# Two transformer blocks on one core: a 16-column product turned to the feature side, x read after the first modulation weights, sums in two pieces

### Which function is being tuned?

```python
def adaln_sublayer(x, m, f, ln_g, ln_b):
    shift, scale, gate = m[:, None, 0], m[:, None, 1], m[:, None, 2]
    y = f(x * (1 + scale) + shift)
    return layer_norm(DEEPNORM_ALPHA * x + (1 + gate) * y, ln_g, ln_b)

def hybrid_mixer(u, pos, w_in, w_out, conv_w, a_log, dt_bias, norm_g):
    a_q, a_k, a_v, i_q, i_k, i_w, b_qkv, b_a, b_b, b_z = jnp.split(u @ w_in, EVEN_SPLITS, axis=-1)
    out_a = dsa_attention(heads(a_q, A_HEADS), heads(a_k, A_HEADS), heads(a_v, A_HEADS),
                          heads(i_q, IDX_HEADS), i_k, i_w, pos)
    out_b = gdn_mixer(b_qkv, b_a, b_b, b_z, conv_w, a_log, dt_bias, norm_g)
    return jnp.concatenate([out_a.astype(u.dtype), out_b], axis=-1) @ w_out

def gdn_mixer(qkv, a, b, z, conv_w, a_log, dt_bias, norm_g):
    qkv = jax.nn.silu(causal_depthwise_conv(qkv, conv_w))
    q, k, v = jnp.split(qkv.astype(jnp.float32), 3, axis=-1)
    q = l2_normalize(q.reshape(bsz, seq, B_HEADS, B_HEAD_DIM))
    k = l2_normalize(k.reshape(bsz, seq, B_HEADS, B_HEAD_DIM))
    g = -jnp.exp(a_log.astype(jnp.float32)) * jax.nn.softplus(a.astype(jnp.float32) + dt_bias.astype(jnp.float32))
    beta = jax.nn.sigmoid(b.astype(jnp.float32))
    ...

def hybrid_mixer_2(...):
    ...
    g_a, g_b, g_c = jnp.split(jax.nn.sigmoid(merge), N_BRANCH, axis=-1)
    z = g_a * (o_moba @ w_branch_moba) + g_b * (o_nsa @ w_branch_nsa) + g_c * (o_gla @ w_branch_gla)
    return z @ w_out
```

### Which lines change?

- Hybrid mixer: the 16-column product keeps its 16 weight columns stationary and streams 256 tokens into a 16x256 tile; VectorE copies it to `smT`, TensorE turns it back in two transposes, VectorE copies it to `sm`. The modulation sum "b" comes between the product and the transposes. In the delta chain on ScalarE a `yield` lies between the logarithms and the exponentials, and conv2's four SiLUs come together at its end.
- Opening: x is read after the first two sets of modulation weights; its first two feature tiles are turned after the first modulation product and the other six after the first modulation sum. In the first group ScalarE and VectorE split one weight unit ahead of the first modulated input and two behind it, and the position tables of VectorE come after that group.
- MLA: the inverse root mean squares are made for each half of the tokens, with one power instruction of two columns each.
- Second block: the third branch's gate product and sum are made in two column halves of 512, and a transpose waits for its half only.
- Last sublayer: the second half of the tokens is finished, added and stored in two column halves.

```diff
--- before.py
+++ after.py
@@ -524,12 +524,13 @@
-def pe_final(pe, M, tag, hT, ready, nk, src, emptied, late=LATE, at=0, beside=None):
+def pe_final(pe, M, tag, hT, ready, nk, src, emptied, late=LATE, at=0, beside=None, halves=False):
     banks = [fill(pe, M, at + b, *emptied(b // 2)) for b in range(4)]
-    def products(t, k, v):
+    def products(t, k, v, halves=(0, 1)):
         pe.each(*ready(k, t))
-        for c in range(2):
+        for c in halves:
             last = mm3(pe, banks[2 * t + c], hT[:, k, t * P:(t + 1) * P], v[:, 0, c * 512:c * 512 + 512], k == 0,
@@ -547,8 +548,12 @@
             beside(k)
+    if halves:
+        for uid, k, v in held:
+            last = products(1, k, v, (0,))
+        last.then_inc(*pe.ev("yh", tag))
     for uid, k, v in held:
-        products(1, k, v).then_inc(*pe.ev("used", uid))
+        products(1, k, v, (1,) if halves else (0, 1)).then_inc(*pe.ev("used", uid))
     M.uid[tag, "y"] = uid
@@ -1138,14 +1143,15 @@
 def pe_open(pe, M):
-    pe.wait_ge(*pe.on("ld_x"))
-    for j in range(4):
+    def turn(j):
         bank = fill(pe, M, j, ("x_turned", j))
+        pe.wait_ge(*pe.on("ld_x"))
         for k in range(2):
...
         last.then_inc(*pe.ev("x_tr", j))
     for q in range(5):
@@ -1162,6 +1168,8 @@
             pe_open_chunk(pe, M, 1, q - 1)
+        else:
+            turn(0)
         if q < 4:
@@ -1170,6 +1178,9 @@
             pe_open_chunk(pe, M, 2, q - 1)
+        else:
+            for j in range(1, 4):
+                turn(j)
     pe.wait_ge(*pe.on("ld_con2"))
@@ -1197,24 +1208,35 @@
+def act_x_turned(act, M, j):
+    act.wait_ge(*act.on("x_tr", j))
+    act.activation(x_turned(M)[:, 2 * j:2 * j + 2, :], M.bank(j).rearrange("p (k s) -> p k s", s=S),
+                   ACT.Copy).then_inc(*act.ev("x_turned", j))
 def act_open(act, M):
-    for j in range(4):
-        act.wait_ge(*act.on("x_tr", j))
-        act.activation(x_turned(M)[:, 2 * j:2 * j + 2, :], M.bank(j).rearrange("p (k s) -> p k s", s=S),
-                       ACT.Copy).then_inc(*act.ev("x_turned", j))
     _, sv = first_bias(M)
...
         act.activation(both_sums(M), M.bank(7), ACT.Copy).then_inc(*act.ev("mod_ms", 4 + q))
-        act_unit(act, M, OPEN - 1)
+        if q:
+            act_unit(act, M, OPEN - 1)
+        else:
+            act_x_turned(act, M, 0)
+            act_unit(act, M, 1)
         act.wait_ge(*act.on("mod_fix", 4 + q))
...
                            bias=sv[:, 0, k:k + 1]).then_inc(*act.ev("u_hi", -1, k))
-        act_unit(act, M, 1)
+        if q:
+            act_unit(act, M, 1)
+        else:
+            for j in range(1, 4):
+                act_x_turned(act, M, j)
+            act_unit(act, M, OPEN - 1)
         if q == 1:
@@ -1223,11 +1245,14 @@
         ks, u = slice(2 * q, 2 * q + 2), open_u(M, q)
-        dve_unit(dve, M, OPEN - 1)
+        if q:
+            dve_unit(dve, M, OPEN - 1)
         dve.wait_ge(*dve.on("first_b"))
...
             *dve.ev("mod_fix", 4 + q))
+        if not q:
+            dve_unit(dve, M, 1)
         dve.wait_ge(*dve.on("mod_fix", 4 + q))
@@ -1239,15 +1264,20 @@
         dve.tt(M.uT.lo[:, ks, :], u, M.uT.hi[:, ks, :].bitcast(F32), ALU.subtract).then_inc(*dve.ev("u_lo", -1, q))
-        dve_unit(dve, M, 1)
+        if q:
+            dve_unit(dve, M, 1)
+        else:
+            dve_unit(dve, M, OPEN - 1)
+            dve_positions(dve, M)
     dve.wait_ge(*dve.on("ld_con2"))
...
 def sp_open(sp, M):
-    sp.dma(M.x[:, :, :], M.A["x"].rearrange("b (t p) d -> p (b t) d", p=P)).then_inc(*sp.dv("ld_x"))
     for q in range(4):
...
         sp_mod(sp, M, 4 + q)
+        if q == 0:
+            sp.dma(M.x[:, :, :], M.A["x"].rearrange("b (t p) d -> p (b t) d", p=P)).then_inc(*sp.dv("ld_x"))
         sp_units(sp, M, OPEN)
@@ -1689,6 +1719,7 @@
         self.v = self.cv[:, 8:12, :].rearrange("p a s -> p (a s)").rearrange("p (t d) -> p t d", t=T)
+        self.smT = flat(self.KD[0])[0:16, 0:S]
         self.out = self.whole.rearrange("p t h d -> p t (h d)")
@@ -1748,10 +1779,8 @@
     pe_feat(pe, M, "conv1", w[:, :, 2632:3144], 512, uT, ready, lambda i: ("conv", i + 4))
-    pe_front_mod(pe, M, "b")
     pe.back.append(pe_delta(pe, M, H))
-    pe_tok(pe, M, "sm", None, 0, 16, uT, KD, ready, lambda t: ("pj_dve", "sm", t),
-           [(w[:, :, 2112:2120], 0, 8), (w[:, :, 3656:3664], 8, 16)])
+    pe_small(pe, M, H)
     pe.back.append(pe_decays(pe))
@@ -1779,6 +1808,27 @@
+def pe_small(pe, M, H):
+    w = H.w
+    (uid, v), = pe_units(pe, M, KD, 16, "b", (w[:, :, 2112:2120], 0, 8), (w[:, :, 3656:3664], 8, 16))
+    M.uid["sm"] = uid
+    bank = next_bank(pe, M, ("pj_dve", "smT"))
+    pe.wait_ge(*pe.on("lo", uid))
+    for k in range(KD):
+        last = mm3(pe, bank[0:16, 0:S], v[:, k, :], M.uT[:, k, :], k == 0, k == KD - 1)
+        if k == KD // 2 - 1:
+            pe.tick()
+    last.then_inc(*pe.ev("used", uid))
+    pe.tick()
+    pe_front_mod(pe, M, "b")
+    bank = next_bank(pe, M, ("pj_dve", "sm"))
+    pe.wait_ge(*pe.on("pj_dve", "smT"))
+    for t in range(T):
+        last = tr(pe, M, bank[:, 16 * t:16 * t + 16], H.smT[:, t * P:(t + 1) * P])
+    last.then_inc(*pe.ev("sm_tr"))
 def pe_front_mod(pe, M, place):
@@ -1837,7 +1887,7 @@
-def act_conv(act, M, H, tag, i0, keep_last):
+def act_conv(act, M, H, tag, i0, keep_last, silu=True):
@@ -1846,12 +1896,13 @@
                        scale=H.cw[:, 36 + i:37 + i]).then_inc(*act.ev("conv_own", i))
-        if i:
+        if i and silu:
             act_silu(act, H, i - 1)
...
     if not keep_last:
-        act_silu(act, H, i)
+        for i in range(i0, i + 1):
+            act_silu(act, H, i)
@@ -1908,14 +1959,14 @@
     act_conv(act, M, H, "conv1", 4, False)
+    act.back.append(act_delta(act, M, H))
+    for _ in range(2):
+        bank_of(act)
+        act.tick()
+    act_unit(act, M)
     act_mod(act, M, 6)
-    act.back.append(act_delta(act, M, H))
-    banks = [bank_of(act) for _ in range(T)]
-    tok_units(act, M, KD, 16, act_unit)
-    act.tick()
-    act_unit(act, M)
     act.back.append(blank(3))
-    act_conv(act, M, H, "conv2", 8, False)
+    act_conv(act, M, H, "conv2", 8, False, False)
     act.flags.add("conv_done")
@@ -1964,16 +2015,16 @@
     dve_conv(dve, M, H, "conv1", 4)
-    dve_front_mod(dve, M)
     dve.back.append(dve_delta(dve, M, H))
-    banks = [bank_of(dve) for _ in range(T)]
-    tok_units(dve, M, KD, 16, dve_unit)
-    for t in range(T):
-        dve.wait_ge(*tok_made(dve, M, "sm", t))
-        dve.copy(H.sm[:, t, :], M.bank(banks[t])[:, 0:16]).then_inc(*dve.ev("pj_dve", "sm", t))
+    dve.tick()
+    dve.wait_ge(*dve.on("used", M.uid["sm"]))
+    dve.copy(H.smT, M.bank(bank_of(dve))[0:16, 0:S]).then_inc(*dve.ev("pj_dve", "smT"))
     dve.tick()
     dve_unit(dve, M)
-    dve.wait_ge(*dve.on("pj_dve", "sm", 1))
+    dve_front_mod(dve, M)
+    dve.wait_ge(*dve.on("sm_tr"))
+    dve.copy(H.sm, M.bank(bank_of(dve))[:, 0:32].rearrange("p (t n) -> p t n", t=T)).then_inc(*dve.ev("pj_dve", "sm"))
+    dve.wait_ge(*dve.on("pj_dve", "sm"))
     dve.ts(H.iw, H.sm[:, :, 0:8], 8.0 ** -0.5, None, ALU.mult).then_inc(*dve.ev("pj_dve", "iw"))
@@ -2021,7 +2072,7 @@
     pool.back.append(pool_delta(pool, M, H))
-    ticks(2 * len(tok_rows(KD, 16)))
+    ticks(2)
     pool.back.append(pool_decays(pool, M, H))
@@ -2067,7 +2118,7 @@
     act.activation(H.par[:, 0:4], H.par[:, 0:4], ACT.Exp)
-    act.wait_ge(*act.on("pj_dve", "sm", 1))
+    act.wait_ge(*act.on("pj_dve", "sm"))
     act.activation(H.be, H.sm[:, :, 12:16], ACT.Exp, scale=-1.0).then_inc(*act.ev("decay_act", "be"))
@@ -2222,10 +2273,11 @@
         act.activation(H.sqs[i], H.sqs[i], ACT.Ln).then_inc(*act.ev(q, "ln", i))
+    yield
     for i in range(4):
...
         act.activation(H.sqs[i], H.sqs[i], ACT.Exp, scale=-0.5).then_inc(*act.ev(q, "rs", i))
-    yield from blank(3)
+    yield from blank(2)
     while not {"g_set", "conv_done"} <= act.flags:
@@ -2693,8 +2745,9 @@
     dve_mod(dve, M)
-    dve.each(dve.on("ld_mg", 0), dve.on("ld_mg", 1), dve.on("mla_p", "rs"))
-    for t in range(T):
+    dve.each(dve.on("ld_mg", 0), dve.on("ld_mg", 1))
+    for t in range(T):
+        dve.wait_ge(*dve.on("mla_p", "rs", t))
         dve.stt(L.cb[:, t, 0:384], L.cb[:, t, 0:384], L.ss[:, t, 0:1], L.gb[:, 0:384], ALU.mult, ALU.mult)
@@ -2749,15 +2802,16 @@
     L, q = Mla(M), "mla_p"
-    pool.wait_ge(*pool.on("mla_v", "ss", 1))
-    pool.ts(L.ss[:, :, 0], L.ss[:, :, 0], 1.0 / 384, 1e-6, ALU.mult, ALU.add)
-    pool.ts(L.ss[:, :, 1], L.ss[:, :, 1], 1.0 / 256, 1e-6, ALU.mult, ALU.add).then_inc(*pool.step(q))
-    pool.wait_ge(*pool.prev(q))
-    h = M.neghalf.broadcast_to([P, T])
-    pool.tt(L.ss[:, :, 0], L.ss[:, :, 0], h, ALU.pow)
-    pool.tt(L.ss[:, :, 1], L.ss[:, :, 1], h, ALU.pow).then_inc(*pool.ev(q, "rs"))
+    for t in range(T):
+        r = L.ss[:, t, 0:2]
+        pool.wait_ge(*pool.on("mla_v", "ss", t))
+        pool.ts(L.ss[:, t, 0:1], L.ss[:, t, 0:1], 1.0 / 384, 1e-6, ALU.mult, ALU.add)
```

(46 more changed lines are left out.)

### What does the profiler show before the change?

One profiled execution on the slowest core, in us unless ns is written; L12 is line 12 of the kernel. 1 busy time (PEld: TensorE's weight loads), 2 busy tenths in 40 slices (PEclk: granted clock), 3 DMA queues, 4 the chain that ended last, 5 costly groups with the idle time before them and its releaser, 6 DMA issues.

```text
span 2281.5 us, 30473 instructions
## 1 busy us (share of the span) xinstructions
PE 2143.8 (94%) x12400; PEld 1763.9 (77%) x12400; DVE 1379.3 (60%) x1992; ACT 996.5 (44%) x1567; POOL 251.8 (11%) x288
## 2 busy tenths in 40 slices
PE   7999889989999999978999989999999989998999
PEld 5777777867777777766767867777899877777997
DVE  4544767757555644665755555757666556666673
ACT  3443453324443544435443434434555335344552
POOL 0000200012000200022210021320000112400000
PEclk9999989999999999989999999999999999999999
DMA  9776753437776776653656645235566553454664
GB/s 321 258 259 232 194 159 93 133 102 253 243 240 215 253 243 216 215 188 121 199 186 197 204 129 128 84 112 165 163 182 188 158 149 93 130 157 138 186 188 135
DMA packets 374380, 411.08 MB, mean 180 GB/s; under 512 B 27511, under 2 KB 319707, under 8 KB 374240
## 3 DMA queue, kind: packets, MB, share of 16 engines
q1 hardware_dynamic: 367392, 388.37, 55.1%
q0 software_dynamic: 6848, 20.76, 3.0%
HBM read 406.45 MB, written 2.62 MB: 179 GB/s over the span
## 4 chain that ended last, share of the span: by engine, by line
PE 79%; DVE 9%; ACT 5%; issue 2%; DMA 2%; POOL 2%; SPq 1%; DVEq 0%; POOLq 0%; ACTq 0%
PE ps L171 76%; PE ps L174 3%; DVE arena L180 2%; ACT whi L177 2%; DVE wlo L180 1%; ACT arena L177 1%; DMA raw<-in_ffn_w_up 1%; DVE arena L192 1%; DVE tmp L180 1%; DVE small L198 1%; ACT uh L177 1%; DVE tmp L192 1%; SPq L222 1%; ACT L177 1%; POOL x L180 0%
## 5 line engine op out<-in xcount | busy, mean ns | idle before, releaser
L180 DVE TENSOR_TENSOR wlo<-raw,whi 128x1024 fp32r<-128x1024 f32 (+1 forms) x592 | 722.1, 1241 | 445.6 <-ACT whi L177 442.8
L177 ACT ACTIVATE whi<-raw 128x1024 fp32r<-128x1024 f32 (+1 forms) x592 | 606.8, 1049 | 311.6 <-DMA raw<-in_w_up 82.2
L171 PE MATMUL ps<-whi,uh 128*128 128x512 f32 (+1 forms) x1298 | 533.4, 411 | 25.3 <-DVE wlo L180 6.7
L171 PE MATMUL ps<-wlo,uh 128*128 128x512 f32 (+1 forms) x1298 | 513.7, 396 | 0.0
L171 PE MATMUL ps<-whi,ul 128*128 128x512 f32 (+1 forms) x1298 | 416.4, 396 | 0.0
L171 PE MATMUL ps<-whi,arena_r 128*128 128x512 f32 x1184 | 371.8, 392 | 3.5 <-DVE arena_r L180 2.5
L171 PEld LDWEIGHTS ps<-whi,uh 128*128 128x128 f32 x1298 | 249.0, 192 | 108.5 <-issue 38.3
L171 PE MATMUL ps<-uh,whi 128*128 128x256 f32 x984 | 285.8, 290 | 12.2 <-DVE arena L192 9.3
L171 PEld LDWEIGHTS ps<-whi,ul 128*128 128x128 f32 x1298 | 247.5, 191 | 57.5
L171 PEld LDWEIGHTS ps<-wlo,uh 128*128 128x128 f32 x1298 | 249.5, 192 | 51.1
L171 PE MATMUL ps<-ul,whi 128*128 128x256 f32 x984 | 281.5, 286 | 0.0
(11 more groups left out here) (218 smaller groups left out, 1807.8 us busy)
## 6 DMA issues: line engine op xcount, KB each, us to landing
arena<-in_mod_w SPq DMA_DIRECT2D x62, 1024.0 KB, 6.9
raw<-in_w_in SPq DMA_DIRECT2D x90, 512.0 KB, 3.7
raw<-in_ffn_w_gate SPq DMA_DIRECT2D x176, 256.0 KB, 4.0
raw<-in_ffn_w_up SPq DMA_DIRECT2D x176, 256.0 KB, 4.7
raw<-in_ffn_w_down SPq DMA_DIRECT2D x88, 512.0 KB, 4.0
raw<-in_w_up SPq DMA_DIRECT2D x88, 512.0 KB, 4.0
raw<-in_w_down SPq DMA_DIRECT2D x44, 512.0 KB, 3.5
raw<-in_hyb_w_in SPq DMA_DIRECT2D x32, 512.0 KB, 4.8
```

The source lines that it names most:

```text
L171: return Nothing() if self.raw is None else self.raw.matmul(out, l, r, start=start, stop=stop)
L177: return Nothing() if self.raw is None else self.raw.activation(out, src, func, **kw)
L180: return Nothing() if self.raw is None else self.raw.tensor_tensor(out, a, b, op)
```

### How fast was the old version?

| what | value |
|---|---|
| median of 3 runs | 2287.6 us (2284.26 to 2295.67) |
| profiled execution: its own time | 2283.36 us |
| span of its profile | 2281.5 us |
| TensorE (PE) busy | 2143.8 us, 94% |
| VectorE (DVE) busy | 1379.3 us, 60% |
| ScalarE (ACT) busy | 996.5 us, 44% |
| GpSimd (POOL) busy | 251.8 us, 11% |
| mean granted TensorE clock | 0.971 of full speed |
| DMA, mean over the span | 180 GB/s |
| chain that ended last | PE 79%, DVE 9%, ACT 5%, issue 2%, DMA 2%, POOL 2% |

### Faster or slower?

New time over old: 0.9916, so faster.

| | median | runs | ratio to before, 95% interval |
|---|---|---|---|
| before | 2285.32 us | 6 | |
| after | 2267.5 us (2260.21 to 2274.85) | 6 | 0.9916 [0.9889, 0.9942] |

Between the medians the kernel became faster by 17.8 us, 0.78%; the ratio compares the means and gives 0.84%. The profiled execution took 2266.78 us with a span of 2265.0 us, 16.5 us less than the span before. Lines of its page: the span, TensorE's busy time and the shares of the chain that ended last.

A forecast was written before the change was run, and what follows sets the result against it. TensorE is busy for most of the span, so only shortening its work or its waits counts. Terms of minus 7 (hybrid), 1, 1.5, 1.5 and 0.8 were summed to minus 12 us, from 2287.6 to 2275.5 us; range 2268 to 2284 us.

The forecast's parts named there:

- The 16-column product with its clock: Hybrid mixer: 24 matmuls of about 3 us plus two transposes replace 6.8 us, minus 3.5; about 1.5 more if clock holds.
- the rival that the narrow weights would keep it low: Hybrid mixer: narrow weights also keep TensorE's clock low; with two other effects 2289 us; no chance of its own given.
- TensorE's wait for ScalarE behind it: Hybrid mixer, before VectorE's taps: splitting ScalarE's block and postponing conv2's SiLUs saves 2.5 of 6.42 us idle.
- the number of table loads would hardly fall: Hybrid mixer, ScalarE's block of exponentials and logarithms: loads of 1.28 us stay nearly as many; no separate gain given.
- MLA: MLA norm: two powers of 1.40 us halve and half of the normalization moves ahead of them, minus 1.5 us.
- Opening: Kernel start: one weight unit fewer ahead of the first product, at 21.83 us after 3.32 us idle, gives perhaps 1 us.
- Gate sums: Both mixers' gate sums: the split lets half of 1.94 us of transposes run before the last sum, twice, minus 1.5 us.
- Last output: Kernel end: half of the 1.23 us addition and some of the store go, minus 0.8 us.

### Why was the prediction wrong?

It expected faster by 12 us, 2275.5 us within 2268 to 2284 us; measured were 17.8 us and 2267.5 us, half a microsecond under the range. The direction and the first cause were right; two terms of the sum were too small, one of them because a line of the diff was passed over, and two smaller ones were too large. The prediction's parts for the hybrid mixer, 3.5, 1.5 and 2.5 us, make 7.5 us, where it went on with 7.

The main cause of the gain is the hybrid mixer's part, the product on the feature side together with ScalarE's split block: with it alone the kernel took 2275.24 us against 2284.86 us before, ratio 0.9953 [0.9937, 0.9968], and with all the rest but without it 2279.72 us, ratio 0.9973 [0.9958, 0.9987].

- **The 16-column product with its clock: 5 us predicted, 5.2 us measured. Right.** Before, 48 matmuls that stream 16 columns took 6.8 us; on the feature side 24 that stream 256 columns take 2.8 us. The granted clock had fallen to half, 1.2 GHz, under the former, was 0.50 from 298 to 302 us and 0.70 from 302 to 306 us, and so slowed conv2's first matmuls too (starts 0.21 us apart instead of 0.12 us for some 17 of them, about 1.6 us by these rows, as the 1.5 us counted); after the change it is 1.00 from 286 to 314 us, so the rival that the narrow weights would keep it low did not come.
- **TensorE's wait for ScalarE behind it: 2.5 us counted, 4.7 us measured. This term was mis-sized.** The stretch fell from 38.5 us to 33.9 us. The prediction counted only 2.5 us of the wait of 6.42 us and nothing beside it. After the change TensorE waits 2.56 us there and 0.50 us once more, 3.4 us less: conv2's evacuations come 11.7 and 16.5 us behind the decays' first matmul, where it was 15.5 and 18.5 us. The granted clock was also lower before (0.50 from 322 to 326 us, never below 0.77 in that stretch after); that this makes up the other 1.3 us is not shown. That the number of table loads would hardly fall was right: five before and five after, 1.28 us each. Their place decides. With the logarithms and exponentials in one block the stretch took 38.6 us with five loads, with SiLUs between the evacuations 38.4 us with six, and with both 38.2 us with five: each of the two puts a table load, and what runs behind it, ahead of one of two evacuations, and only both edits free the pair. The Trainium skill states under "ScalarE activation tables: per-element evaluation and per-set limits", section "What a function is on this engine", that two functions of different sets are one load of 1283 ns apart; the 1.28 us rows agree.
- **MLA: 1.5 us predicted, 4.5 us measured. Here a step was missing.** The norm by halves, which the prediction spoke of, gave 1.8 us; TensorE's wait ahead of the transposes behind it fell from 3.59 to 2.28 us. The other 2.7 us come from a line that neither the prediction nor the list of the change names: the same hunk of the diff moves x's update on GpSimd (`pool_x`) ahead of the modulation bias. Before, the update ran from 998.27 to 1009.9 us beside the rotations of the first queries. The timeline of DVE before shows the split and the rotations there, that of POOL two operations of the update, and that of PE the wait:

```profile
1001.61 2.69 DVE L180 TENSOR_TENSOR wlo<-raw,whi 128x1024 fp32r<-128x1024 f32 x1 [3.14 <-ACT whi L177]
...
1007.57 3.58 DVE L180 TENSOR_TENSOR arena<-arena,small 128x256 f32<-128x256 f32 x4
```

```profile
1000.81 2.40 POOL L180 TENSOR_TENSOR x<-tmp,lngb 128x1024 f32<-128x1024 f32 x1
1003.18 3.38 POOL L180 TENSOR_TENSOR tmp<-tmp,lngb 128x1024 f32<-128x1024 f32 x1
```

```profile
1012.90 0.77 PE L171 MATMUL ps<-whi,uh 128*128 128x512 f32 x1 [4.50 <-ACT arena L177]
```

In these rows the two engines take turns. The split starts while GpSimd's operation of 2.40 us runs, which ends at 1003.21 us, and it ends at 1004.30 us, 1.1 us later, where it usually takes 1.23 us in all; GpSimd's next operation takes 3.38 us, for it starts inside the split. Of the four rotation operations only the first is long, 2.58 us, and it ends 0.3 us after GpSimd's last; the others take 0.41 us each.

After the change the update runs from 968.86 us, beside weight splits that TensorE does not wait for, and the rotations are free of it. DVE and PE after:

```profile
968.70 7.30 DVE L180 TENSOR_TENSOR wlo<-raw,whi 128x1024 fp32r<-128x1024 f32 x3
...
993.80 1.43 DVE L180 TENSOR_TENSOR arena<-arena,small 128x256 f32<-128x256 f32 x4
```

```profile
996.98 0.47 PE L171 MATMUL ps<-whi,uh 128*128 128x512 f32 x1 [0.88 <-ACT arena L177]
```

The three splits take 7.30 us instead of 2.95 us, and TensorE has no wait there; the four rotation operations take 1.43 us instead of 3.58 us, and TensorE waits 0.88 us instead of 4.50 us. With the update alone put back late the wait was 4.52 us again, and the stretch to the first turned queries 37.2 us instead of 33.9 us. Up to the next feed-forward's first product the difference of the means is 2.7 us, and that single kernel took only 0.7 us more than the changed one: the attention behind it took 97.2 to 100.9 us, with the update early or late, so how much of the 3.3 us reaches the end is less sure than that it arises here. The Trainium skill says in "SBUF — State Buffer", section "Who interferes with whom", that a VectorE instruction with two SBUF inputs contends with a GpSimd instruction that reads SBUF, and one with at most one SBUF input does not. The trace agrees: the split, which has two, took 2.69 us instead of 1.23 us, and copies from PSUM in the same stretch kept their time (0.74 us for two, 0.75 us elsewhere).
- **Opening: 1 us predicted, nothing measured.** The prediction counted an earlier first product as a gain. The first product starts 1.7 us earlier, but the second group then waits 1.5 us because VectorE's position operations now stand ahead of it. With these operations put first again the third group began 1.9 us earlier and met the DMA of its modulation weights, a wait of 1.6 us. Up to the mixer the kernels take 249.1 us in the mean (248.7 to 249.7), with and without the change of the opening, and already at a product that starts at 114.4 us in the profile before the means are 114.2 and 114.0 us. The step that failed is that an earlier first product counts: the second group waited for VectorE, and with VectorE out of the way the third waited for its weights. What paces the groups in the kernel before was not tried.
- **Gate sums: 1.5 us predicted, 0.4 us measured by the means, and most of that not by the edit.** The prediction let half of eight transposes of 1.94 us run before the last sum, in both mixers. These 1.94 us held a lowered clock: the granted clock was 0.60 from 1588 to 1592 us, and the eight transposes just ahead of them took 1.06 us. With only the 16-column product changed, and the gate sums whole, the second eight took 1.06 us too, at a granted clock of 1.00:

```profile
1582.13 1.06 PE L174 MATMUL ps<-con,mb 128*128 128x128 f32 x8 [1.45 <-DVE mb L180]
```

That kernel's first mixer took 91.0 us, the changed kernel's 91.2 us and that of the profile before 92.3 us. The changed kernel with the logarithms and exponentials in one block again, whose gate sums are split, took 92.1 us there, with four transposes of 1.11 us instead of 0.66 us at a granted clock of 0.57. So the 0.6 us follow the clock of the execution; at the full clock the last transpose ends 0.1 us earlier in either mixer. Four transposes fewer come behind the last sum, but VectorE needs eight operations of about 0.69 us for four of 1.23 us, and the transposes meet four waits instead of two.
- **Last output: 0.8 us predicted, 1.1 us measured. Right.**

The measured terms add up to 15.9 us. That lies within the interval of the gain, 13 to 25 us, and stages of the same code differed by such amounts between executions: the first conv feed-forward's stretch took 136.4 us in the profile before and 133.7 us in that after. The prediction also started from a median of three runs, 2287.6 us; with more runs before is at 2285 us, and from there its 12 us give 2273 us.

### What carries over to other kernels?

When a diff moves work of an engine off the chain, ask which operations of the neighbours it ran beside, and how long these are when it is elsewhere: the same 128x1024 split took 1.23 us alone and 2.69 us beside GpSimd. Before a row's time is halved in a sum, compare it with the same work next to it: eight transposes took 1.94 us at a lowered clock and 1.06 us just before. Judge table loads by what stands behind them, not by their number: two edits that were worth nothing alone removed 4.7 us together. An earlier start is worth only what the next supplier allows, so look at what the second and third group wait for before counting the first.

### What did the runs show of the hardware?

- TensorE's granted clock fell to half while it was issuing matmuls without a pause: 48 that stream 16 columns over 128 stationary ones, after 16 that stream 256. With 16 stationary columns and 256 streamed it stayed whole. It also fell in single executions of the same code: eight transposes of the gate sums took 1.94 us in two of the three profiles with whole sums, at a granted clock of 0.60 in one and 0.66 in the other, and 1.06 us at 1.00 in the third.
- A loaded weight set of 16 columns is no slower to stream against: its 24 matmuls start 0.12 us apart, like those with 128 columns.
- GpSimd's elementwise operations of 128x1024 and VectorE's operations on two SBUF operands took turns, a whole operation at a time. A split of 1.23 us that met one took 2.69 us, one rotation operation 2.58 us instead of 0.41 us, and GpSimd's own operation of 2.4 us took 3.4 us when it met a split.
- The same feature-side matmuls run at slightly different paces from one execution to the next, at a granted clock of 1.00 in both profiles: 50 us of them before were behind those of after by some 1.1 us (starts 0.120 and 0.117 us apart).
